# One ring of eight slots for raw weight tiles and their lower parts, in a hybrid decoder trunk on eight cores

## What was changed

`raw` has eight slots in place of four, and `w_lo` is no buffer of its own any more: it is a second name, with type float32r, for the same bytes, and DVE writes the lower part over the raw tile from which it is made. `w_hi` keeps four slots, so the three take the same room as before. A slot is now free when the product of its tile is done, so the fetch of tile i waits for product i - 8. The EARLY tile has a slot in the ring's count (its lower part is written there), into which nothing is fetched.

```diff
-RAW_N, PART_N, ACC_N = 4, 4, 3
+RAW_N, PART_N, ACC_N = 8, 4, 3
...
+        raw_at = nc.sbuf_base + -nc.sbuf_base % 32
         raw = sb("raw", [P, RAW_N, QW])
+        w_lo = nc.alloc_sbuf_tensor_at("w_lo", [P, RAW_N, QW], F32R, offset=raw_at)
         w_hi = sb("w_hi", [P, PART_N, QW], F32R)
-        w_lo = sb("w_lo", [P, PART_N, QW], F32R)
...
-        in_ring = [i for i in range(ST.n) if i != EARLY]
-        turn_of = {i: turn for turn, i in enumerate(in_ring)}
-
         def raw_of(i):
-            return raw[:, turn_of[i] % RAW_N, :]
+            return raw[:, i % RAW_N, :]
+
+        def lo_of(i):
+            return w_lo[:, i % RAW_N, :]
 
         def raw_there(eng, i):
-            turn = turn_of[i]
-            eng.wait_ge(raw_in[turn % RAW_N], 16 * (turn // RAW_N + 1))
+            fetched = sum(n != EARLY for n in range(i % RAW_N, i + 1, RAW_N))
+            eng.wait_ge(raw_in[i % RAW_N], 16 * fetched)
...
-            for turn, i in enumerate(in_ring):
-                if turn == 1:
+            for i in range(ST.n):
+                if i == 1:
...
-                if turn >= RAW_N:
-
-                    sp.wait_ge(lo_made, in_ring[turn - RAW_N] + 1)
+                if i == EARLY:
+                    continue
+                if i >= RAW_N:
+
+                    sp.wait_ge(mm_done, i - RAW_N + 1)
                 if i < WHOLE:
-                    sp.dma_start(raw_of(i), weights[i]).then_inc(raw_in[turn % RAW_N], 16)
+                    sp.dma_start(raw_of(i), weights[i]).then_inc(raw_in[i % RAW_N], 16)
                     continue
...
-                hi, lo = w_hi[:, i % PART_N, :], w_lo[:, i % PART_N, :]
+                hi, lo = w_hi[:, i % PART_N, :], lo_of(i)
...
-                dve.tensor_tensor(w_lo[:, i % PART_N, :], raw_of(i), w_hi[:, i % PART_N, :].bitcast(F32),
+                dve.tensor_tensor(lo_of(i), raw_of(i), w_hi[:, i % PART_N, :].bitcast(F32),
                                   ALU.subtract).then_inc(lo_made, 1)
```

More of the change, by code:

```diff
@@ L872, in _ @@
             for kt in range(KT):
-                ins = pe.matmul(acc[0][:, 0:T], w_lo[:, 0, kt * P:(kt + 1) * P], a_hi[:, kt, :], start=False,
+                ins = pe.matmul(acc[0][:, 0:T], lo_of(0)[:, kt * P:(kt + 1) * P], a_hi[:, kt, :], start=False,
                                 stop=kt == KT - 1)
@@ L1169, in split @@
                         dve.wait_ge(last_hi, 4 * (i - WHOLE) + m + 1)
-                        dve.tensor_tensor(w_lo[:, i % PART_N, cols], raw_of(i)[:, cols],
+                        dve.tensor_tensor(lo_of(i)[:, cols], raw_of(i)[:, cols],
                                           w_hi[:, i % PART_N, cols].bitcast(F32), ALU.subtract).then_inc(last_lo, 1)
@@ L1175, in split @@
                     for m, cols in enumerate(PIECES):
-                        ins = dve.tensor_tensor(w_lo[:, i % PART_N, cols], early[m],
+                        ins = dve.tensor_tensor(lo_of(i)[:, cols], early[m],
                                                 w_hi[:, i % PART_N, cols].bitcast(F32), ALU.subtract)
```

## The program it belongs to

```python
h = _rmsnorm(x, norm_mix)
proj = h @ w_in                       # q, k, v, gate rank, r of branch A; q, f, i, r of branch B; two merge gates
...
o_a, s_a = _chunked_gated_linear_attention(qa, ka, va, log_ga, s_gla)
o_a = _rmsnorm(o_a, gla_norm).reshape(B, L, GLA_HEADS * GLA_DV).astype(x.dtype) * jax.nn.silu(r_a)
...
o_b, s_b = _chunked_gated_linear_attention(qb, kb, ib, log_f, s_hg)
o_b = _rmsnorm(o_b, hg_norm).reshape(B, L, HG_HEADS * HG_DV).astype(x.dtype) * jax.nn.silu(r_b)

merged = jax.nn.sigmoid(m_a) * (o_a @ w_branch_a) + jax.nn.sigmoid(m_b) * (o_b @ w_branch_b)
x = x + merged @ w_out

hid = jnp.square(jax.nn.relu(_rmsnorm(x, norm_mlp) @ w_up))
x = x + hid @ w_down
```

## Baseline

| | |
|---|---|
| times of three runs | 1177.24, 1217.2, 1257.59 us |
| profiled execution, its own time | 1179.3 us |
| span of its slowest core (cores 1169.2 to 1177.5) | 1177.5 us |
| PE busy | 1025.7 us (87%) |
| DVE busy | 904.4 us (77%) |
| ACT busy | 766.8 us (65%) |
| `w_hi` copies on ACT | 316, mean 1911 ns |
| `w_lo` subtractions on DVE | 316, mean 2303 ns |
| transfers into `raw` | 316 of 1024 KB, median 8.0 us from issue to landing |
| HBM read | 341.61 MB |

### Profiler output for the unedited kernel

One profiled execution on the slowest core, in us unless ns is written; L12 is line 12 of the kernel. 1 busy time (PEld: TensorE's weight loads), 2 busy tenths in 40 slices (PEclk: granted clock), 3 DMA queues, 4 the chain that ended last, 5 costly groups with the idle time before them and its releaser, 6 DMA issues.

```text
span 1177.5 us, 15635 instructions; the slowest of 8 cores (1169.2 to 1177.5 us)
## 1 busy us (share of the span) xinstructions
PE 1025.7 (87%) x6234; PEld 792.4 (67%) x6234; DVE 904.4 (77%) x928; ACT 766.8 (65%) x730; POOL 111.4 (9%) x152
## 2 busy tenths in 40 slices
PE   5989999999999999999999988687787877686776
PEld 5977878888888988898888865354454543354343
DVE  5679577767698688689779798787777787777776
ACT  6686475666566566666576576676766676666664
POOL 1012101010021211211212100000000000000000
PEclk9999899999999999999999999999999899988988
DMA  9877689888989799879978999999999999999995
GB/s 286 266 234 267 212 276 291 267 278 262 302 258 326 264 281 307 298 258 293 300 264 274 301 299 337 318 333 334 341 341 342 338 342 321 340 323 338 339 325 190
DMA packets 52025, 349.26 MB, mean 297 GB/s; under 512 B 6114, under 2 KB 6515, under 8 KB 11504
## 3 DMA queue, kind: packets, MB, share of 16 engines
q1 hardware_dynamic: 48960, 338.24, 87.6%
q0 software_dynamic: 2992, 10.01, 2.6%
HBM read 341.61 MB, written 6.62 MB: 296 GB/s over the span
## 4 chain that ended last, share of the span: by engine, by line
PE 41%; DMA 25%; DVE 17%; ACT 9%; issue 6%; POOL 2%; SPq 0%; DVEq 0%; ACTq 0%
DMA raw<-weights 25%; DVE w_lo L1180 12%; ACT w_hi L932 8%; PE acc L695 6%; PE acc L718 6%; PE acc L696 6%; PE acc L697 6%; PE acc L719 6%; PE outs L672 3%; PE scored L672 3%; PE sums L672 1%; POOL tots L607 1%; POOL k L598 1%; DVE suffix L1210 1%; DVE hid_t L1288 0%
## 5 line engine op out<-in xcount | busy, mean ns | idle before, releaser
L1180 DVE TENSOR_TENSOR w_lo<-raw,w_hi 128x2048 fp32r<-128x2048 f32 x316 | 725.7, 2303 | 218.7 <-ACT w_hi L932 215.6
L932 ACT ACTIVATE w_hi<-raw 128x2048 fp32r<-128x2048 f32 x316 | 602.9, 1911 | 199.3 <-DMA raw<-weights 173.5
L695 PE MATMUL acc<-a_parts,w_hi 128*128 128x264 f32 x880 | 256.4, 291 | 7.6 <-DVE w_lo L1180 7.5
L696 PE MATMUL acc<-a_parts,w_hi 128*128 128x264 f32 x880 | 251.3, 286 | 0.0
L697 PE MATMUL acc<-a_parts,w_lo 128*128 128x264 f32 x880 | 251.0, 285 | 0.0
L718 PE MATMUL acc<-w_hi,own_h 128*80 128x512 f32 x416 | 170.4, 410 | 15.7 <-DVE w_lo L1180 13.4
L695 PEld LDWEIGHTS acc<-a_parts,w_hi 128*128 128x128 f32 x880 | 167.7, 191 | 13.1 <-DVE w_lo L1180 10.8
L718 PE MATMUL acc<-w_hi,own_a 128*80 128x512 f32 x320 | 132.0, 413 | 46.1 <-DVE w_lo L1180 43.2
L696 PEld LDWEIGHTS acc<-a_parts,w_hi 128*128 128x128 f32 x880 | 167.7, 191 | 1.3 <-issue 0.7
L697 PEld LDWEIGHTS acc<-a_parts,w_lo 128*128 128x128 f32 x880 | 166.9, 190 | 0.0
L719 PE MATMUL acc<-w_lo,own_h 128*80 128x512 f32 x416 | 164.2, 395 | 0.0
(11 more groups left out here) (229 smaller groups left out, 977.1 us busy)
## 6 DMA issues: line engine op xcount, KB each, us to landing
raw<-weights SPq DMA_DIRECT2D x316, 1024.0 KB, 8.0
raw<-weights SPq DMA_DIRECT2D x12, 256.0 KB, 6.4
work<-x_t SPq DMA_DIRECT2D x4, 528.0 KB, 9.6
st<-state_gla POOLq DMA_DIRECT2D x4, 512.0 KB, 12.0
gla_prompt<-ps POOLq DMA_DIRECT2D x8, 256.0 KB, 7.6
gla_sample<-st POOLq DMA_DIRECT2D x4, 512.0 KB, 9.4
st<-state_hgrn POOLq DMA_DIRECT2D x4, 256.0 KB, 8.9
hgrn_prompt<-ps POOLq DMA_DIRECT2D x4, 256.0 KB, 8.0
```

The lines of the kernel that those rows point to most:

```text
L695: pe.matmul(sums, hi[:, cols], a_hi[:, kt, :], start=kt == 0, stop=False)
L696: pe.matmul(sums, hi[:, cols], a_lo[:, kt, :], start=False, stop=False)
L932: act.activation(w_hi[:, i % PART_N, :], raw_of(i), ACT.Copy).then_inc(hi_made, 1)
L1180: dve.tensor_tensor(w_lo[:, i % PART_N, :], raw_of(i), w_hi[:, i % PART_N, :].bitcast(F32), ALU.subtract).then_inc(lo_made, 1)
```

## On the chip

Change in run time: -1.1%.

The changed kernel takes 1165.87 us (median of 22 runs, the lowest 1164.28). The ratio to the kernel before is 0.9894, 95% interval [0.9866, 0.9922]. On 1177.2 us that is a saving of 12.5 us, with an interval of 9 to 16.

What follows compares the result with a forecast made beforehand. TensorE was taken as the limit to about 690 us, then the weight stream. Early waits (3 us), one more tile in hand (3) and late idle moments (2 to 3) sum to 8 to 9 us off 1177.2: 1169 us, range 1150 to 1181.

Steps and rivals of the forecast that it cites:

- The regimes: Whole kernel: TensorE sets the pace up to about 690 us, the weight stream from 700 us on.
- No transfer waits for more, the engines' work stays: Weight transfers: none waits for more than before, many start earlier; work on each engine stays the same.
- many transfers would be under way at once: Late regime: five or so tiles in flight where about 2.6 were, with transfers of 15 to 20 us.
- The late rate: Late regime: the same 340 GB/s, so 0 us, or 2 to 3 us where an engine now and then falls idle.
- a larger gain: Behind 700 us: the 12.4 us loop may be the limit; 5% off, 24 us, 1153 us; faster by over 2% had 0.17.
- The stock at the entry: Start of the late regime: reach eight tiles, some seven before, so one more tile in hand, about 3 us.
- Earlier PE waits in the early part: Early regime, 200 to 700 us: some of PE's idle time is late transfers, about 3 us to save.
- The sum: Whole kernel: 8 to 9 us off the undisturbed 1177.2 us, giving 1169 us.
- The fear that more transfers under way would delay the states and the early tiles: Early regime: outstanding weight transfers delay states' loads and stores and early tiles, a few us in each of eight units: 1183 us.

## Looking back

### Why the prediction was right and where it was wrong

The main cause of the measured 12.5 us (ratio 0.9894) is that a transfer may start earlier: with the new buffers and in-place writing kept, and only the old wait put back on every transfer (for the lower part of the tile four turns earlier), the ratio to the kernel before was 0.9989 [0.9947, 1.0031]. The saving has two parts. With the longer reach only in the late part, behind about 680 us, where the weight stream sets the pace, it was 6.4 us (1170.9 us, the kernel before beside it 1177.3), and 5.1 us more came when the reach was also long in the 150 us ahead of that part (1165.8 us).

**The regimes.** The forecast read TensorE as the limit up to about 690 us and the weight stream from 700 us on. That held: in the last 20 us before 700 us PE was busy 16.88 us in both traces of the same core, and all that was won is in bytes moved.

**No transfer waits for more, the engines' work stays.** The first follows from the kernel's waits, but for the four transfers behind the EARLY tile: their product is one tile later than the one that the old wait implied. They fall in the late part, where the old ring was held up for longer by the lower parts. The second held: the subtraction took 2306 ns (2303 before), and the profile has the same 15635 instructions. The forecast that many transfers would be under way at once held too, 18.57 us in one step of the chain where 15 to 20 us were forecast.

**The late rate: the step that failed.** The forecast took a DMA share of 1.00 at 340 GB/s as full, and put 0 us on the late part, or 2 to 3 where an engine now and then falls idle; the sum of 8 to 9 us holds the 2 to 3. It measured 6.4 us with the long reach in the late part alone. As a mean of the eight cores the kernel before streamed at 331.5 GB/s from 700 to 800 us and at 336.0 from 800 to 1100 us; the changed kernel at 340.1 and 340.0. Those differences are 0.86 and 1.2 MB, together 6 us at 340 GB/s. Both kernels show a share of 1.00 in the first of these stretches on every core; in the second the kernel before shows 0.99 on four of its eight. The 340 GB/s in the forecast was one core's best 100 us of the kernel before; that core's other windows up to 1100 us read 329, 334 and 335.

The traces say in part where the kernel before lost these 2.6 and 1.2%. In windows of 5 us, over all eight cores, from 700 to 800 us the windows with a share of 0.99 or more averaged 334.7 GB/s before and 343.2 after (340.8 when the changed kernel was run again). So most of the difference there is a lower rate of DMA engines that show as busy. From 800 to 1100 us such windows averaged 340.0 before and 341.7 after, but 78 of 480 windows of the kernel before had a share under 0.98, and 44 of the changed kernel. So there it is mostly moments in which the engines fell idle, for which the forecast had allowed 2 to 3 us. A kernel with eight slots but a reach of six, whose transfers took 11.8 us, streamed at 338.1 GB/s from 700 to 800 us, between the 8.5 us and 331.5 of the old ring and the 18.1 us and 340.1 of the new one. Why fewer tiles under way stream more slowly at a full share stays open.

The forecast also named a larger gain: that the loop of four slots is itself the limit, with 5% off the late 480 us, 24 us. Its direction is what was found, at 2.6% and 1.2% of the rate. The 5% was said to be DVE's pace, but it doesn't follow from DVE's busy share of 78% there, and nothing of it went into the sum.

The Trainium skill, in HBM Reference, section Specifications (TRN2), puts the effective bandwidth of one core at about 358 GB/s when its pair shares the memory. The best eight-core means measured here, 340 to 341 GB/s from 800 to 1100 us, are 95% of that figure and the 336 of the kernel before is 94%; no run here reaches the figure over a stretch of 100 us.

**The stock at the entry: right mechanism, wrong size.** The forecast had seven tiles of reach before and eight after, one tile more in hand, 3 us. Two kernels that differ only in the reach of tiles 128 to 167, the 150 us ahead of the late part, differed by 5.1 us and, by 700 us, by 1.7 MB, which is 1.6 tiles of 1.05 MB. The changed kernel itself had moved 1.7 MB more than the kernel before by 660 us, and 2.7 MB by 700 us. The error was to count how far the split is programmed ahead (three tiles) and not how far it is ahead in the trace. When the kernel before issued a transfer, the lower parts were 2.9 tiles ahead of the products from 200 to 400 us, but 2.4 from 600 to 660 us, 2.7 from 660 to 680 us, 1.6 from 680 to 700 us and 1.1 from 700 to 800 us. Its four raw slots so reached 6.4 to 6.7 tiles ahead between 600 and 680 us, 5.6 in the last 20 us of the early part and 5.1 in the late one, against eight.

**Earlier PE waits in the early part: 3 us forecast, about 1 us found in the trace and none in the time.** PE's idle time between 200 and 700 us fell from 7.0 to 5.9 us (means of the eight cores), and the product of tile 168 was done at 695.0 us in place of 696.0. With the old wait put back on all transfers up to 530 us the kernel still measured 0.9903 [0.9882, 0.9923], no different from the full change.

**The sum.** 8 to 9 us were forecast, 12.5 measured; 1169 us against 1165.9, inside the range. That the sum came so near is in part luck: the term of 3 us that was hardly there hid part of the two that were too small, which measured 5.1 and 6.4 us where the sum has 3 and 2 to 3. The fear that more transfers under way would delay the states and the early tiles, 1183 us, wasn't borne out: in the first 20 us PE was busy 6.8 us in place of 7.2 (eight-core means, with single cores between 5.8 and 8.4), and the product of tile 100 was done at 443.2 us in place of 444.5.

**What was learned beyond it.** The stock lasts only if the long reach does: with the long reach for all transfers up to about 680 us and the old wait behind, the ratio was 1.0023 [0.9964, 1.0082]. On the core looked at, the DMA engines then fell to a share of 0.69 in the 20 us where the old wait came back, and by the eight-core means 1.9 MB of lead at 660 us shrank to 0.4 at 700 us.

### What to carry to other kernels

Where two stages of a buffer have slots of their own, and the second can be written over the first, one shared ring of the same size can reach farther than both together, because neither can be full while the other is empty: here eight shared slots gave a reach of eight tiles where four and four gave 6.9 at best and 5.1 in the late part. Take the old reach from the trace and not from the program, above all where the limit changes hands. Read what is won in bytes moved by a given time, summed over the stretches and over all cores, and look at that same place: here fetching ahead before it paid only when the stream didn't pause behind it. And don't take a DMA share of 1.00 for the top rate: compare the GB/s of several stretches and of all cores first, and count how many tiles are under way.

### What the hardware showed that was not expected

A core's 16 DMA engines can show a busy share of 1.00 at rates that differ by 2.6%: 331.5 GB/s with four slots and landings of 8 to 8.5 us, 340.1 with eight slots and landings of 18 us (eight-core means, 700 to 800 us). And the unchanged kernel doesn't take the same time in every group of runs: about 1186 us in one, and 1177 and 1179 in others. In the first of these groups a kernel with the same old wait streamed at 332.6 GB/s between 800 and 1100 us, against 336.0 for the kernel before elsewhere. Two groups with 1186 and 1177 us are on record under the same chip number, so whether this is the chip or the occasion isn't shown.
